# Scan inverses kept as two compact diagonal blocks, level products on quarters of the array

## The edit

X and XT are held as the two diagonal 64x64 blocks side by side (64 columns for each head in place of 128). The level products below the last become 64x64 matmuls, two per head, one in the lower rows and columns of the array and one in the upper ones. Joins, inner copies and Y copies have 256 elements per partition in place of 512. The masks still cover 512 elements; the last level reads the unmasked matrix, so its two masks per turn for quads 1 and 2, and one for quad 0, are gone. The solves want a dense XT, so there is a wide copy XTw, filled by two ScalarE copies per quad and turn ("widen") and by the last join. The first turned inverse comes from 64x64 products with the identity, and the first placing into XT takes two copies in place of one.

```diff
-    Xp = [E.sb(f"X{q}", [P, 2, GR, P]) for q in range(Q)]
-    XTp = [E.sb(f"XT{q}", [P, 2, GR, P]) for q in range(Q)]
+    Xp = [E.sb(f"X{q}", [P, 2, GR, HALF]) for q in range(Q)]
+    XTp = [E.sb(f"XT{q}", [P, 2, GR, HALF]) for q in range(Q)]
+    XTw = [E.sb(f"XTw{q}", [P, 2, GR, P]) for q in range(Q)]
...
+            def level_y(q, m, bank, masked):
+                for h in range(GR):
+                    for part in (LOWER, UPPER):
+                        last = pe.matmul(out_block(bank, h, part), masked[part, h, part], x_halves(q, m, h, part),
+                                         start=True, stop=True)
+                return last
+
+            def level(bank, stationary, moving):
+                for h in range(GR):
+                    for part in (LOWER, UPPER):
+                        last = pe.matmul(out_block(bank, h, part), stationary[part, h, :], moving[part, h, :], start=True, stop=True)
+                return last
...
             def gy(i, o, v):
-                    for h in range(GR):
-                        last = pe.matmul(ps[:, 1, h * P:(h + 1) * P], gNM[:, h, :], x_halves(0, m, h), start=True, stop=True)
-                    last.then_inc(s["gy_product"], 1)
+                    level_y(0, m, 1, gNM).then_inc(s["gy_product"], 1)
...
             def z(i, u):
-                    for h in range(GR):
-                        last = pe.matmul(ps[:, 2, h * P:(h + 1) * P], B[u % 2][:, h, :], Y[u % 2][:, h, :],
-                                         start=True, stop=True)
-                    last.then_inc(s["z_product"], 1)
+                    level(2, inner_blocks[1 + u % 2], Y[u % 2]).then_inc(s["z_product"], 1)
...
             def g_solve(i, d):
                 pe.wait_ge(s["gxt_joined"], LAST * i + LAST)
+                pe.wait_ge(s["g_widened"], 2 * i + 2)
...
                 pe.wait_ge(s["xt_joined"], UNITS * i + UNITS)
+                pe.wait_ge(s["widened"], 4 * i + 4)
                 solve(i, 2)
...
+            def place_first(q, made):
+                for part in (LOWER, UPPER):
+                    act.activation(fixed_columns(XTp[q], 0, part),
+                                   first_inverse[q][part, :, part].rearrange("p h (a b) -> p h a b", b=2), ACT.Copy).then_inc(made, 1)
...
+            def widen(q, made):
+                for part in (LOWER, UPPER):
+                    act.activation(XTw[q][part, :, :, part].rearrange("p a h n -> p (a h) n"),
+                                   XTp[q][part, :, :, :].rearrange("p a h n -> p (a h) n"), ACT.Copy).then_inc(made, 1)
...
                 turned(i, 3, 1, 1)
+                g_widen(i)
                 xt_first(i, 1)
...
                         y_copy(i, u)
+                    if u >= X_UNITS:
+                        xt_widen(i, u - X_UNITS + 1)
...
+            def of_level(to, q, mask):
+                return pool.tensor_tensor(both_columns(to), both_columns(NTc[q][:, :, :]), bcm(mask, 2 * GR), ALU.mult)
...
-                for u in range(9, UNITS):
+                for u in range(9, X_UNITS):
                     mask(i, u)
```

More of the change, by code:

```diff
@@ L1285, in recurrences @@
     NTc = [E.sb(f"NT{q}", [P, GR, P]) for q in range(Q)]
-    Xp = [E.sb(f"X{q}", [P, 2, GR, P]) for q in range(Q)]
-    XTp = [E.sb(f"XT{q}", [P, 2, GR, P]) for q in range(Q)]
-    X = [Xp[quad[g]][:, slot[g], :, :] for g in range(G)]
-    XT = [XTp[quad[g]][:, slot[g], :, :] for g in range(G)]
+    HALF = P // 2
+    LOWER, UPPER = slice(0, HALF), slice(HALF, P)
+    BLOCK = GR * HALF
+    Xp = [E.sb(f"X{q}", [P, 2, GR, HALF]) for q in range(Q)]
+    XTp = [E.sb(f"XT{q}", [P, 2, GR, HALF]) for q in range(Q)]
+    XTw = [E.sb(f"XTw{q}", [P, 2, GR, P]) for q in range(Q)]
+    XT = [XTw[quad[g]][:, slot[g], :, :] for g in range(G)]
     NM = [E.sb(f"NM{j}", [P, GR, P]) for j in range(2)]
-    Y = [E.sb(f"Y{j}", [P, GR, P]) for j in range(2)]
+    Y = [E.sb(f"Y{j}", [P, GR, HALF]) for j in range(2)]
+    U_g = [E.sb(f"U_g{d}", [P, GR, P]) for d in range(2)]
     gNM, gY, gB = (E.sb(n, [P, GR, P]) for n in ("gNM", "gY", "gB"))
@@ L1315, in recurrences, with compact @@
     R = [gNM[:, :, :], gY[:, :, :]] + [NM[g // 2 - 1][:, :, (g % 2) * RN:(g % 2 + 1) * RN] for g in range(2, G)]
-    U = [X[g][:, :, 0:width[g]] for g in range(G)]
+    U = [U_g[0][:, :, :], U_g[1][:, :, :]] + [Xp[quad[g]][:, slot[g], :, :] for g in range(2, G)]
+    def compact(ap):
+        return ap.rearrange("p h n -> p (h n)")[:, 0:BLOCK].rearrange("p (h n) -> p h n", n=HALF)
+    gYc = compact(gY[:, :, :])
     first_inverse = [gB[:, :, :], B[0], B[1]]
+    inner_blocks = [compact(b) for b in first_inverse]
     inc_cols = [slice(1, EDGES), slice(0, P)]
@@ L1321, in recurrences @@
     start_col, end_col = [0, P], [P, 0]
-    both_levels = E.sb("both_levels", [P, LEVELS, P])
-    first_level = E.sb("first_level", [P, P])
+    both_levels = E.sb("both_levels", [P, LAST, HALF])
+    first_level = E.sb("first_level", [P, HALF])
+    ident_c = E.sb("ident_c", [P, HALF])
     incl = [E.sb(f"incl{d}", [P, P]) for d in range(2)]
@@ L1394, in in_halves @@
         return ap.rearrange("p h (a b n) -> p (h a) b n", b=2, n=1 << m)
[L1396 to L1405, removed]
@@ L1407, in quarter, with mixed_halves, x_halves @@
-    def quarter(bank, h, rows, cols):
-        return ps[rows, bank, h * P + cols.start:h * P + cols.stop]
+    def mixed_halves(pair, m, first, h=None, part=slice(0, P)):
+        n, rows = 1 << m, pair[part, :, :, :]
+        at, blocks = (0, BLOCK // (2 * n)) if h is None else (h * HALF, HALF // (2 * n))
+        step = BLOCK if first == 0 else -BLOCK
+        return bass.AP(rows.tensor, rows.offset + first * BLOCK + at, [rows.ap[0], [2 * n, blocks], [step + n, 2], [1, n]])
+    def x_halves(q, m, h=None, part=slice(0, P)):
+        return mixed_halves(Xp[q], m, 1, h, part)
@@ L1411, in last_x, with xt_halves, both_columns, out_block @@
+    def xt_halves(q, m, h=None, part=slice(0, P)):
+        return mixed_halves(XTp[q], m, 0, h, part)
+    def both_columns(ap):
+        return ap.rearrange("p h (a n) -> p (h a) n", n=HALF)
+    def out_block(bank, h, part):
+        return ps[part, bank, h * HALF:(h + 1) * HALF]
+    def out_blocks(bank, part=slice(0, P)):
+        return ps[part, bank, 0:BLOCK].rearrange("p (h n) -> p h n", n=HALF)
     def last_x(q, h):
-        return Xp[q][LOWER, slot[0], h, LOWER], Xp[q][UPPER, slot[1], h, UPPER]
+        return Xp[q][LOWER, slot[0], h, :], Xp[q][UPPER, slot[1], h, :]
@@ L1415, in last_xt, with fixed_columns @@
     def last_xt(q, h):
[L1417 to L1427, removed]
+        return XTp[q][UPPER, slot[0], h, :], XTp[q][LOWER, slot[1], h, :]
+    def fixed_columns(pair, first, part=slice(0, P)):
+        rows = pair[part, :, :, :]
+        step = BLOCK if first == 0 else -BLOCK
+        return bass.AP(rows.tensor, rows.offset + first * BLOCK, [rows.ap[0], [HALF, GR], [2, HALF // 2], [step + 1, 2]])
@@ L1429, in ident_columns @@
     def ident_columns():
-        rows = ident[:, :]
-        return bass.AP(rows.tensor, rows.offset, [rows.ap[0], [0, GR], [2, P // 2], [1, 2]])
+        rows = ident_c[:, :]
+        return bass.AP(rows.tensor, rows.offset, [rows.ap[0], [0, GR], [2, HALF // 2], [1, 2]])
     B_ORDER = ((0, 0), (1, 0), (0, 1), (1, 1))
@@ L1519, in w_sums, with last_y @@
                 last.then_inc(s["w_sums"], 1)
-            def g_first(i, o):
-                pe.wait_ge(s["g_first_made"], nth(1, i, o, 1))
+            def level_y(q, m, bank, masked):
                 for h in range(GR):
-                    last = pe.transpose(ps[:, 0, h * P:(h + 1) * P], gB[:, h, :], ident[:, :])
-                last.then_inc(s["g_first_turned"], 1)
-            def last_y(q, bank, masked):
+                    for part in (LOWER, UPPER):
[7 more added lines that the diff above has]
+                return last
+            def last_y(q, bank):
                 for h in range(GR):
                     x_fwd, x_bwd = last_x(q, h)
-                    pe.matmul(quarter(bank, h, UPPER, LOWER), masked[LOWER, h, UPPER], x_fwd, start=True, stop=True)
-                    last = pe.matmul(quarter(bank, h, LOWER, UPPER), masked[UPPER, h, LOWER], x_bwd, start=True, stop=True)
+                    pe.matmul(out_block(bank, h, UPPER), NTc[q][LOWER, h, UPPER], x_fwd, start=True, stop=True)
+                    last = pe.matmul(out_block(bank, h, LOWER), NTc[q][UPPER, h, LOWER], x_bwd, start=True, stop=True)
                 return last
@@ L1536, in last_zt, with turn_first, g_first @@
                     xt_fwd, xt_bwd = last_xt(q, h)
-                    pe.matmul(quarter(3, h, LOWER, UPPER), y[UPPER, h, LOWER], xt_fwd, start=True, stop=True)
-                    last = pe.matmul(quarter(3, h, UPPER, LOWER), y[LOWER, h, UPPER], xt_bwd, start=True, stop=True)
-                return last
+                    pe.matmul(out_block(3, h, LOWER), y[UPPER, h, :], xt_fwd, start=True, stop=True)
```

(103 more changed lines are left out.)

23 lines of the change are left out of this document (9 added, 14 removed).

## The program it belongs to

```python
def gated_delta_chunked(q, k, v, g, beta):       # 4 heads, both directions
    ...
    L = jnp.where(strict, jnp.einsum('bhnik,bhnjk->bhnij', k_beta, k) * decay, 0.0)
    rhs = jnp.concatenate([v_beta, k_beta * jnp.exp(g)[..., None]], -1)
    sol = lax.linalg.triangular_solve(eye + L, rhs, left_side=True, lower=True)
    ...
    def step(S, inp):
        qk_c, qd_c, kd_c, u_c, w_c, gl_c = inp
        v_new = u_c - jnp.einsum('bhck,bhkv->bhcv', w_c, S)
        o = jnp.einsum('bhck,bhkv->bhcv', qd_c, S) + jnp.einsum('bhij,bhjv->bhiv', qk_c, v_new)
        S = S * jnp.exp(gl_c)[..., None, None] + jnp.einsum('bhck,bhcv->bhkv', kd_c, v_new)
        return S, o

def rwkv7_scan(r, w, k, v, a_vec, b_vec, reverse):   # 8 heads, both directions
    def step(S, inp):
        r_t, w_t, k_t, v_t, a_t, b_t = inp
        Sa = jnp.einsum('bhvk,bhk->bhv', S, a_t)
        S = S * w_t[:, :, None, :] + Sa[..., None] * b_t[:, :, None, :] + v_t[..., None] * k_t[:, :, None, :]
        return S, jnp.einsum('bhvk,bhk->bhv', S, r_t)
```

## Where the time went without the edit

| | |
|---|---|
| time before, median of 3 runs | 4326.65 us (4324.95 to 4332.65) |
| the profiled execution | 4323.73 us, span 4321.9 us |
| mean granted TensorE clock | 0.964 |
| PE busy over the span | 4093.2 us (95%), 24576 instructions |
| VectorE, ScalarE, GpSimd busy | 51%, 32%, 27% |

### One profiled run, no edit

The page is one execution under the profiler, slowest core; times in us unless marked ns, Lnnn a source line. Parts: engine busy times, 40 slices in busy tenths (PEclk is TensorE's granted clock), DMA queues, the critical chain, the costliest instruction groups (busy, mean ns, idle before and its releaser), DMA issues. The chain is left out here.

```text
span 4321.9 us, 61238 instructions
## 1 busy us (share of the span) xinstructions
PE 4093.2 (95%) x24576; PEld 3545.0 (82%) x24576; DVE 2215.2 (51%) x3183; ACT 1370.7 (32%) x2213; POOL 1152.9 (27%) x640
## 2 busy tenths in 40 slices
PE   7999886999999998899999999789998899999999
PEld 6888765999999997788888888678886788888887
DVE  5643366666666666643333333566663333333334
ACT  4321364444444443421111111434543311111112
POOL 1121264333333432411111111223331211111113
PEclk8999877999999998999999999799999999999999
DMA  4231594111111113311111111300003211111112
GB/s 128 77 98 63 153 306 161 60 59 51 63 50 60 55 40 132 109 47 39 39 36 34 36 39 39 108 10 7 4 1 114 77 39 39 39 39 39 39 39 97
DMA packets 205554, 288.00 MB, mean 67 GB/s; under 512 B 31216, under 2 KB 148272, under 8 KB 205376
## 3 DMA queue, kind: packets, MB, share of 16 engines
q1 hardware_dynamic: 205376, 285.50, 20.1%
HBM read 207.47 MB, written 77.99 MB: 66 GB/s over the span
## 5 line engine op out<-in xcount | busy, mean ns | idle before, releaser
L846 DVE TENSOR_TENSOR top_acc<-top_acc,ffn_down 128x512 f32<-128x512 f32 x600 | 412.2, 687 | 358.6 <-PE ffn_down L111 357.9
L109 PE MATMUL ffn_up<-hT_ffn_high,ffn_w_high 128*128 128x512 f32 (+1 forms) x1536 | 544.3, 354 | 4.9 <-DVE hT_ffn_low L808 4.9
L111 PE MATMUL ffn_up<-hT_ffn_high,ffn_w_low 128*128 128x512 f32 (+1 forms) x1536 | 544.0, 354 | 0.0
L110 PE MATMUL ffn_up<-hT_ffn_low,ffn_w_high 128*128 128x512 f32 (+1 forms) x1536 | 543.9, 354 | 0.0
L109 PE MATMUL ffn_down<-ffn_w_high,ffn_f_high 128*128 128x512 f32 x1280 | 498.6, 390 | 0.0
L110 PE MATMUL ffn_down<-ffn_w_low,ffn_f_high 128*128 128x512 f32 x1280 | 498.3, 389 | 0.0
L111 PE MATMUL ffn_down<-ffn_w_high,ffn_f_low 128*128 128x512 f32 x1280 | 497.9, 389 | 0.0
L835 DVE TENSOR_TENSOR ffn_square<-ffn_relu 128x512 f32<-128x512 f32 (+1 forms) x192 | 146.8, 765 | 640.9 <-ACT ffn_relu L761 640.9
L791 POOL TENSOR_TENSOR ffn_w_low<-up_w_raw,ffn_w_high 128x2048 fp32r<-128x2048 f32 x32 | 147.5, 4610 | 734.1 <-ACT ffn_w_high L767 721.3
L109 PEld LDWEIGHTS ffn_up<-hT_ffn_high,ffn_w_high 128*128 128x128 f32 x1536 | 290.7, 189 | 46.5 <-issue 5.5
L794 POOL TENSOR_TENSOR ffn_w_low<-up_w_raw,ffn_w_high 128x2048 fp32r<-128x2048 f32 x32 | 147.0, 4595 | 671.9 <-ACT ffn_w_high L753 671.9
(11 more groups left out here) (477 smaller groups left out, 8918.6 us busy)
## 6 DMA issues: line engine op xcount, KB each, us to landing
up_w_raw<-in_w_ff SPq DMA_DIRECT2D x64, 1024.0 KB, 5.5
s_tm_both<-prepare_tb SPq DMA_DIRECT2D x20, 512.0 KB, 7.0
s_fm_dir<-prepare_fd SPq DMA_DIRECT2D x20, 512.0 KB, 5.9
scan_tb<-s_tm_both SPq DMA_DIRECT2D x20, 512.0 KB, 3.8
scan_fb<-s_fm_both SPq DMA_DIRECT2D x20, 512.0 KB, 4.7
scan_fd<-s_fm_dir SPq DMA_DIRECT2D x20, 512.0 KB, 5.0
up_w_raw<-s_x SPq DMA_DIRECT2D x20, 512.0 KB, 4.8
top_acc<-in_w_in_even SPq DMA_DIRECT2D x18, 512.0 KB, 5.3
```

What stands on the lines that cost most here:

```text
L109: pe.matmul(out, stationary[0], moving[0], start=start, stop=False)
L110: pe.matmul(out, stationary[0], moving[1], start=False, stop=False)
L111: return pe.matmul(out, stationary[1], moving[0], start=False, stop=stop)
L846: dve.tensor_tensor(a, a, out_of(u), ALU.add).then_inc(added, 1)
```

## On the chip

Faster: a run takes 2.8% less time than it did.

| | before | after |
|---|---|---|
| median | 4326.47 us (4324.95 to 4332.65, 4 runs) | 4204.67 us (4199.60 to 4209.39, 4 runs) |
| span of the profiled execution | 4321.9 us | 4197.8 us |
| PE busy over the span | 4093.2 us | 3951.6 us |
| matmul records | 24576 | 28536 |
| mean granted TensorE clock | 0.964 | 0.966 |

The ratio is 0.9716, with a 95% interval of 0.9699 to 0.9732: 2.84% less, some 122 us. All of it lies in the scan; the last matmul of the last tile's solves starts at 1535.4 us where it started at 1660.2 us.

What follows compares the result with a forecast made beforehand. TensorE was taken to bound the scan: 15.8 us a turn less work, minus 3.5 to 4 us of waits, leaves 12 us a turn, 120 us in ten turns. Forecast 4205 us, range 4165 to 4248.

Steps and rivals of the forecast that it cites:

- Where the work lies: Scan of ten turns: TensorE bounds it, busy 93.8 us of a 95 us turn; the change touches 45 products a turn.
- the price of a quarter product: Levels 1 to 5: a product's 16 records take about 0.46 us, as in the last level; 0.64 us for a lone one.
- The passages between quarter and dense matmuls: Around runs of quarter products: about 0.18 us each; TensorE work still falls by 15.8 us a turn.
- The waits: Units with two or more long side operations: VectorE ends last, ScalarE's copies delay TensorE; 3.5 to 4 us a turn.
- ScalarE's widening copies: Two per quad, near 592 ns each, standing in front of a Y or right-side copy that TensorE waits for.
- GpSimd's masks: Masks on GpSimd keep their 512 elements and 1421 ns, and stay hidden.
- The joins: VectorE's joins fall from 682 ns at 512 elements to about 420 ns at 256.
- The way to the other side: Diagonal quarters do not overlap: a product takes 0.91 us, 20 passages add 0.18 each, near 4365 us; slower had chance 0.03.

## Review

### Why the prediction was right on the time, and which of its steps were not

**The main cause of the measured 2.84%: in a stage that TensorE bounds, each dense 128x128 product became two 64x64 products that run side by side on two diagonal quarters of the array.** Before, TensorE was busy 94.7 of a turn's 95.9 us in the scan, so its time was the turn's time. A product fell from 0.89 us to 0.47 (0.51 at the start of a run of quarter products, 0.56 at its end), the 45 products of a turn (three for each of five levels of three quads) from 41.1 to 24.9 us, and a turn from 95.90 to 84.27. Two runs show it. With the same 64x64 matmuls in an order that leaves only 143 of a turn's 720 records beside another one, in place of 360, the kernel took 4307.7 us (ratio 0.9959), so at least 86% of the gain hangs on the overlap. With the quarter products alone, in the old dense layout with its full-size joins and copies (and with stale values left in the quarters that are not computed), it took 4244.3 us (ratio 0.9808), 68% of the gain. The shares overlap and don't add up: shorter work on VectorE pays only when TensorE is quick enough to wait for it.

The Trainium skill says the same of the array: the page TensorEngine Tiling (Array Packing), Key Properties, has it that different tiles can load weights and multiply in parallel. By that rule, the traces agree: on one quarter a record starts every 0.058 us, and in turns on two quarters a pair does.

**Where the work lies, and the price of a quarter product.** The prediction took TensorE as the bound and read a quarter product from the last level, 0.46 us. Right: 0.47 us.

**The passages between quarter and dense matmuls.** It took 0.18 us for each run of quarter products, 15.8 us a turn less TensorE work. Too small: the measured price is 0.09 us in the last dense record ahead of the run, 0.05 in its first pair, 0.10 in its last record and 0.10 in the first dense record behind, 0.34 us in all. The forecast's 0.18 covers the 0.15 that lies in the quarter rows; the 0.19 in dense rows was put at nothing, and with 20 more such runs a turn (25 where there were 5) it makes 3.9 us. TensorE's busy time fell by 13.3 us a turn and not by 15.8. In a kernel with VectorE's GDN work cut from four heads to one, where TensorE's idle time is back at 1.4 us a turn, the untouched matmuls still took 52.1 us a turn against 48.9.

**The waits.** It set 3.5 to 4 us a turn for new waits. Too large: TensorE's idle time grew from 1.2 to 2.9 us a turn, by 1.7. The place was right in part: VectorE does end last, and the largest waits lie behind its work on the GDN right sides, which the prediction named, and on the GDN outputs, which it did not; none lies behind the state and shift work that it named too. With the work of the right sides, outputs and state cut from four heads to one the kernel took 4183.4 us, 21 us less. The two wrong sizes have opposite signs, and the forecast of 12 us a turn came within 0.4 us of the measured 11.6. So the nearness of 4205 to 4204.67 us owes something to chance.

**ScalarE's widening copies.** The step that put part of the waits there is wrong. Without these copies, six of 0.62 us a turn, so that the solves read an incomplete inverse, the kernel took 4204.6 us, the same to 0.1 us. No wait of TensorE ends on them in the trace, and ScalarE is busy only 33 us of a turn of 84.

**GpSimd's masks** were called hidden. TensorE never waits for them directly, but they are not without effect: since the y product before it got shorter, a mask now starts 0.06 to 0.14 us ahead of VectorE's 512-element add to the GDN outputs, where it used to start 0.21 us behind, and the add takes 1.68 to 1.76 us in place of 0.69. The longest wait of TensorE, 0.67 us a turn at the GDN state, follows these adds; in the two kernels with the quarters of a product one behind the other the add is back at 0.69 us and the wait is gone. TensorE is slower there too, so how much of the wait is this collision and how much the shorter products is open. Besides, the three operations that make the next tile's first GDN inverse on GpSimd now hold TensorE for 0.5 us a turn, which they did not before.

**The joins.** Forecast at 420 ns, measured at 413. Their worth was not priced on its own, and no run shows it alone. With full-size joins VectorE stood behind 5.0 us of TensorE's waits a turn against 2.2, and part of that follows other operations of VectorE that took 1.41 and 1.76 us beside GpSimd in place of 0.69 and 0.68. The Trainium skill, page TensorEngine Tiling (Array Packing), PSUM Bottleneck, says that tiling speeds up TensorE and not the emptying of PSUM. The trace agrees: TensorE's busy time fell by 14% in the scan while VectorE's operations on those PSUM results that still have 512 elements took 0.68 us each as before.

**The way to the other side** was quarters that do not overlap, 0.057 us for each record, near 4365 us. The price holds: on one quarter alone records start every 0.058 us. But no run came to that state. With the four heads of one quarter issued before those of the other, and neighbouring products on the same quarter, the kernel took 4307.7 us and was still 0.4% faster, since three records of each product go beside the other quarter's at the border in its middle. Without these too, 720 records a turn at 0.058 us would end near 4390 us by an estimate from the same rows, so the forecast of that case was sound.

### What to carry to other kernels

Where TensorE is full and a matrix has known zero quarters, issue the quarter products in turns, one quarter and then the other. Put runs of quarter products together, since each run costs about 0.34 us beside dense work, more than half of it in the rows of its dense neighbours. Look at the other engines once TensorE is quicker: VectorE's work on the results then sets waits, and an operation of GpSimd that used to start behind one of VectorE may start ahead of it. Before an order is called free of overlap, count the record starts.

### What the runs showed of the hardware that was not expected

- On one quarter 64x64 records start every 0.058 us, and in turns on two quarters a pair does, so the second quarter is nearly free.
- A coarser issue order takes only part of the overlap away. Wherever the quarter changes, three records go beside the other quarter's, in the middle of a product and across the border of two: with lower before upper everywhere the kernel took 4270.3 us, with the borders of products closed to it 4307.7, with the quarters in turns 4204.7.
- A passage from dense to quarters and back costs 0.34 us in four places: 0.09 in the last dense record ahead, 0.05 in the first pair, 0.10 in the last quarter record, 0.10 in the first dense record behind.
- A VectorE operation with two inputs and its result all in SBUF keeps its time when it starts ahead of a GpSimd operation (0.69 us for 512 elements, 0.42 for 256). Started behind it, it ends 0.55 or 0.28 us after GpSimd does, at up to 1.76 and 1.42 us. Operations that read PSUM keep their 0.68 us either way.
